# DMA transposes for the last five input blocks and for the MLP norm of a decoder layer, with a new order of loads, banks and products between them

## The chip, the cores and the metric

The kernel runs on the eight cores of one Trainium2 chip. Each core works on its own share of the tokens and no core waits for another. The time is device microseconds of the slowest core. Five engines take part in each core: TensorE (PE in the rows) for matrix products and for transposes, VectorE (DVE), ScalarE (ACT), GpSimd (POOL) and SyncE (SP). SyncE, ScalarE and GpSimd also issue DMA transfers.

## The reference

One layer of a hybrid decoder, applied to prompt tokens and to a few new tokens per sample:

```
xn = rms_norm(h, norm_mix);  q, k, v, a, b = split(xn @ w_in);  u = a * sigmoid(b)
attn = sliding-window attention (128 keys, sinks, rotary on a quarter of each head)
conv = silu(layer_norm(causal depthwise conv of u, width 31))
h = h + concat(attn, conv) @ w_out
h = h + relu(rms_norm(h, norm_mlp) @ w_up)^2 @ w_down
y = rms_norm(h, norm_final);  also the last keys, values and u of each sequence
```

The model width is 2048, the MLP width 8192. A core holds 1280 rows: block 0 with 128 rows of context, blocks 1 to 8 with 1024 prompt rows, block 9 with 128 rows of new tokens.

## The kernel before

Every engine has its own program, written out by hand as one list of instructions that it takes in order. Semaphores tie the lists together: `e.wait_ge(s, n)` holds the engine, and all that stands behind on its list, until `s` has counted to `n`. A DMA adds 16 to its semaphore when it has landed.

**First projections.** A block of x (128 rows by 2048, float32) is loaded into one of four buffers `xs`. ScalarE squares and sums it (`act_x_block`, L842), VectorE scales it into bf16 (`dve_norm`, L1104) and counts `s_xn`. TensorE transposes the block in 16 pieces of 128x128 into four PSUM banks (`pe_norm_tr`, L429), and VectorE and ScalarE copy two banks each to `xT` (`dve_norm_ev`, `act_norm_ev`). Then `pe_qkv_proj` (L442) makes 28 products of 16 matmuls, items 0 to 9 being the keys and values of blocks 0 to 9, the rest the queries of blocks 1 to 9 in two halves. After each product ScalarE copies it (`act_qkv_copy`), VectorE rotates it (`dve_rope`), TensorE transposes it (`pe_qkv_tr`, L476) and ScalarE stores it (`act_qkv_ev`).

**Middle stage.** `MID` is a list of gates and values (two products of 16 matmuls each for eight channel groups c and three row groups tg), convolution parts (`pe_conv`, L515, three per channel group, g = 0, 1, 2) and half steps of attention, h1 (scores) and h2 (transpose of probabilities, transpose of outputs `pe_otr` L600, values). TensorE and VectorE walk the same list. The convolution writes PSUM bank 3 for the first seven channel groups, and its parts g = 1 and 2 wait until `dve_y` (L1228) has emptied that bank. The shifted copies `MT` which it reads are made by DMAs, 16 for each channel group, on SP's queue and, for the last group, half of them on ScalarE's.

**Output projection.** `pe_out` (L647) makes 72 products of 8 matmuls. The first 36 use the attention, the last 36 the convolution. VectorE adds each to the residual `h` (`dve_out`, L1373), which is loaded from x again by DMAs (`sp_h`, L1666): column group 0 in two parts (semaphores `d_h[0]` and `d_h[4]`), the others in one each. A row names the line of the instruction, a few lines below the head of its function. Four PSUM banks are in turn, so product i waits for addition i - 4. Between the products stand the last convolution parts and six products for the layer norm (`pe_ln`), and VectorE's parts of that norm are placed by the table `LN_DVE`. In the last 18 products the two last column groups of each block come together, so that block after block is finished: ScalarE sums its squares (`act_sq_part`), VectorE scales block b - 1 (`dve_norm`) after the additions of block b, and TensorE transposes it to `xT2`.

**MLP.** `pe_up` (L674) makes 12 products of 16 matmuls, row group after row group (blocks 1 to 3, 4 to 6, 7 to 9), four for each, and the first four wait until all 72 additions are done (`s_oh` 72). The rest of the layer, from `pe_up9` on, is one unbroken stream of TensorE products with seven products in place of eight for most of the up projection. GpSimd's list loads all weights (`pool_load_w`), each when the buffer's last reader is done.

Of the kernel before, what the change touches and what calls it, by code (L numbers as in the profile page):

```python
# [20 lines left out]
def build_nc():  # L21
# [36 lines left out]
    with es:  # L58
# [40 lines left out]
        xnb_b = xnb + [alloc("xnb2b", [128, D], BF16)]  # L99
        sqscr = [alloc("sqscr%d" % i, [128, 512], BF16) for i in range(2)]  # L100
# [183 lines left out]
        d_y = sem("d_y")  # L284

# [108 lines left out]

        def Hview(ut):
            return ut[:, 1056:1664].rearrange("p (s j) -> p s j", j=38)
# [10 lines left out]
        LN_PE = {7 + 2 * j: (j // 2, j % 2) for j in range(6)}  # L407
        LN_DVE = {11: [("v", 0, 0)], 14: [("v", 1, 0)], 18: [("v", 2, 0)]}
        for j in range(12):
            LN_DVE.setdefault(11 + 2 * j, []).append(("c" if j < 6 else "s", (j % 6) // 2, j % 2))  # L410

# [30 lines left out]
        def pe_qkv_proj(e, qi, k0=0, k1=16):  # L442
# [43 lines left out]
        def pe_gate(e, c, tg):  # L486
# [4 lines left out]
            if i >= 2:  # L491
                e.wait_ge(s_u, i - 1)
            else:
# [9 lines left out]
        def pe_value(e, c, tg):  # L503
# [3 lines left out]
            if i >= 1:  # L507
                e.wait_ge(s_sig, i)
            o = (c % 2) * 128
            for kc in range(16):  # L510
# [30 lines left out]
        def pe_scores(e, a):  # L541
# [3 lines left out]
            else:  # L545
                e.wait_ge(s_evd, 20)
                e.wait_ge(s_eva, 20)
# [167 lines left out]
        def pe_pair(e, s_, ft, j):  # L715
# [5 lines left out]
            else:  # L721
                e.wait_ge(s_ur, 12)
                e.wait_ge(s_evd, evd_after(18))
                e.wait_ge(s_eva, eva_after(18))
# [56 lines left out]
        def pe_program(e):  # L781
# [5 lines left out]
            for i in range(nq + 3):  # L787
                if i == 2:
# [5 lines left out]
                if i < 10:  # L794
# [9 lines left out]
            for what, c, tg in MID:  # L804
                if what == "g":
# [99 lines left out]
        def act_gate(e, c, tg):  # L905
# [5 lines left out]
            else:  # L911
                e.wait_ge(s_tr, 40)
                e.wait_ge(s_xn, 10)
# [98 lines left out]

        def act_w0(e, q):
# [3 lines left out]
        def act_program(e):  # L1017
# [855 lines left out]
```

## Time and profile before

| | us |
|---|---|
| median of 3 runs (lowest, highest) | 1484.56 (1482.52, 1487.12) |
| the profiled execution, slowest core | 1482.5 |
| its span, core 7 (all cores) | 1481.0 (1472.8 to 1481.0) |
| first projections, to the last query transpose | about 143 |
| middle stage | 143 to 369 |
| output projection | 369 to 523 |
| up projection of the first quarter of the MLP's first columns | 523 to 558 |

The span runs from the first to the last instruction of the core, and the run's time lies 1.5 us above it. A row of the timeline gives the start, the time, the engine, the line, the operation, what it writes and reads, the shape, and how many alike were merged; a bracket gives the idle time ahead of it and what ended it. A row of the waits gives a total, a count and the longest. SPq, ACTq and POOL rows with DMA_DIRECT2D are the issuing of a transfer, not its movement.

### The profile page before, as it was taken

To read this page: it belongs to the slowest core of one execution; us is meant where nothing else is said; L and a number is where in the kernel's file an instruction comes from. 1 tells how busy PE (TensorE), PEld (TensorE's weight loads), DVE (VectorE), ACT (ScalarE), POOL (GpSimd) and SP (SyncE) were. 2 spreads that over 40 slices of the span, in tenths; PEclk is the share of its full clock that TensorE was granted. 3 is DMA by queue.
4 is the path that set the end of the run, shared out by engine and by line. 5 is a ranking of instruction groups with operands and counts; after the bars stand their busy time and mean duration, and the time that the engine had idled before them with its cause. 6 is when DMAs were issued, how large, how long until landed. Compare 5 with 4: busy or idle time off the path is not lost.

```text
span 1481.0 us, 24482 instructions; the slowest of 8 cores (1472.8 to 1481.0 us)
## 1 busy us (share of the span) xinstructions
PE 1431.1 (97%) x8280; PEld 691.0 (47%) x8280; DVE 781.2 (53%) x1442; ACT 336.6 (23%) x730; POOL 81.5 (6%) x85
## 2 busy tenths in 40 slices
PE   5999999999899999999999999999999999999997
PEld 3544545555344454444444444444444444444443
DVE  4722677777285765445445445445435435534556
ACT  4722322322354531011002002002101101100245
POOL 0010000000000000000000000000000000000042
PEclk9999999999999999999999999999999999999999
DMA  9985572835953336564354346334533543345346
GB/s 281 202 129 71 95 109 59 147 73 105 295 152 58 58 58 126 84 126 97 65 90 74 58 62 110 58 57 76 95 58 57 91 80 58 57 82 89 58 101 240
DMA packets 95912, 149.59 MB, mean 101 GB/s; under 512 B 4273, under 2 KB 59313, under 8 KB 93393
## 3 DMA queue, kind: packets, MB, share of 16 engines
q0 software_dynamic: 76048, 91.85, 39.4%
q1 hardware_dynamic: 19090, 54.80, 12.1%
q8 instruction: 73, 1.20, 0.3%
q10 hardware_dynamic: 656, 1.38, 0.3%
q14 instruction: 45, 0.37, 0.1%
HBM read 215.61 MB, written 15.99 MB: 156 GB/s over the span
## 4 chain that ended last, share of the span: by engine, by line
PE 90%; DMA 3%; DVE 3%; issue 2%; ACT 1%; SPq 1%; DVEq 0%; ACTq 0%
PE pb L777 25%; PE pb L712 19%; PE sc L777 8%; PE pb L670 8%; PE pb L456 6%; PE sc L712 5%; PE pb L499 4%; PE pb L511 4%; PE pb L696 3%; PE pb L684 2%; DMA xs<-xin 1%; DMA h<-xin 1%; PE pb L537 1%; SPq L1663 1%; PE sc L439 1%
## 5 line engine op out<-in xcount | busy, mean ns | idle before, releaser
L777 PE MATMUL pb<-W,AM 128*128 128x512 bf16 x1728 | 384.7, 379 | 0.0
L777 PEld LDWEIGHTS pb<-W,AM 128*128 128x128 bf16 x1728 | 169.1, 98 | 203.9
L1477 DVE TENSOR_TENSOR h<-h,pb 128x512 f32<-128x512 f32 x216 | 148.5, 687 | 201.2 <-PE pb L777 201.1
L777 PE MATMUL sc<-W,AM 128*128 128x512 bf16 x576 | 136.1, 379 | 0.0
L969 ACT ACTIVATE r<-pb 128x512 f32<-128x512 f32 x15 | 9.0, 597 | 478.0 <-PE pb L696 478.0
L712 PE MATMUL pb<-xT,TB 128*128 128x512 bf16 x480 | 113.4, 379 | 0.0
L456 PE MATMUL pb<-W,xT 128*128 128x512 bf16 x416 | 94.0, 379 | 1.3 <-ACT xT L868 1.0
L777 PEld LDWEIGHTS sc<-W,AM 128*128 128x128 bf16 x576 | 56.4, 98 | 68.0
L1477 DVE TENSOR_TENSOR h<-h,sc 128x512 f32<-128x512 f32 x72 | 49.5, 688 | 67.5 <-PE sc L777 67.5
L712 PE MATMUL pb<-xT,W 128*128 128x512 bf16 x360 | 85.0, 379 | 0.0
L712 PE MATMUL pb<-SA,TB 128*128 128x512 bf16 x360 | 85.0, 379 | 0.0
L1385 DVE TENSOR_TENSOR h<-h,pb 128x512 f32<-128x512 f32 x72 | 49.0, 685 | 51.1 <-PE pb L670 40.2
L712 PEld LDWEIGHTS pb<-xT,TB 128*128 128x128 bf16 x480 | 47.0, 98 | 56.6
L499 PE MATMUL pb<-xT,W 128*128 128x384 bf16 (+1 forms) x384 | 71.9, 343 | 0.9 <-ACT QT L899 0.9
L670 PE MATMUL pb<-W,QT 128*128 128x512 bf16 x288 | 66.1, 389 | 5.5 <-DVE h L1385 5.4
L924 ACT ACTIVATE Pb<-sc,negm 128x128 bf16<-128x128 f32 (+1 forms) x144 | 42.9, 380 | 114.6 <-DVE negm L1279 108.8
L511 PE MATMUL pb<-xT,W 128*128 128x384 bf16 (+1 forms) x384 | 68.2, 331 | 0.0
L670 PE MATMUL pb<-W,ATc 128*128 128x512 bf16 x288 | 63.3, 379 | 0.2
L1425 DVE TENSOR_TENSOR TB<-W 128x1024 bf16<-128x1024 bf16 x60 | 41.2, 687 | 39.2 <-PE pb L712 29.3
L996 ACT ACTIVATE R<-pb 128x512 f32<-128x512 f32 x30 | 17.9, 597 | 189.0 <-PE pb L712 189.0
L456 PEld LDWEIGHTS pb<-W,xT 128*128 128x128 bf16 x416 | 39.5, 98 | 44.6 <-issue 1.9
L857 ACT ACTIVATE sqscr<-h 128x512 bf16<-128x512 f32 x72 | 45.3, 630 | 49.6 <-DVE h L1477 28.1
(190 smaller groups left out, 1628.3 us busy)
## 6 DMA issues: line engine op xcount, KB each, us to landing
W<-w_up POOLq DMA_DIRECT2D x16, 2048.0 KB, 15.4
W<-w_down POOLq DMA_DIRECT2D x16, 2048.0 KB, 14.7
MT<-UT SPq DMA_DIRECT2D x120, 104.0 KB, 2.4
xs<-xin SPq DMA_DIRECT2D x10, 1024.0 KB, 11.6
W<-w_in POOLq DMA_DIRECT2D x8, 1024.0 KB, 15.6
W<-w_out POOLq DMA_DIRECT2D x4, 2048.0 KB, 16.8
y<-h SPq DMA_DIRECT2D x8, 1024.0 KB, 4.7
h<-xin SPq DMA_DIRECT2D x3, 2304.0 KB, 13.9
```

The source lines that it names most:

```text
L456: ins = e.matmul(PB[k][:], xT[:, kc, b * 128:(b + 1) * 128], Wt[:, kc, :], start=(kc == 0), stop=(kc == 15))
L499: ins = e.matmul(PB[(2 * i) % 3][:, 0:t1_ - t0], Wt[:, kc, o:o + 128], xT[:, kc, t0:t1_], start=(kc == 0), stop=(kc == 15))
L511: ins = e.matmul(PB[(2 * i + 1) % 3][:, 0:t1_ - t0], Wt[:, kc, o:o + 128], xT[:, kc, t0:t1_], start=(kc == 0), stop=(kc == 15))
L670: ins = e.matmul(PB[OB[i]][:], lhs, Wt[:, c, (dg % 2) * 512:(dg % 2) * 512 + 512], start=(c == 0), stop=(c == 7))
L696: ins = e.matmul(PB[6][:], xT2[:, kc, 1024:1152], W[(T_MLP + ft) % 2][:, kc, :], start=(kc == 0), stop=(kc == 15))
L712: ins = e.matmul(PB[bank][:], wt[:, kc, :], act[:, kc, :], start=(first and kc == 0), stop=(kc == 7), skip_group_check=True)
L777: ins = e.matmul(PB[DB[i % 4]][:], AM[:, c, (b - 1) * 128:b * 128], Wt[:, c, (dg % 2) * 512:(dg % 2) * 512 + 512], start=(c == 0), stop=(c ...
L857: e.activation(out=scr, in_=h[:, dg, blk - 1, :], func=AF.Square, scale=float(1.0 / np.sqrt(D)), accum_out=sqp[:, 9 * (n // 36) + blk - 1, ...
L924: ins = e.activation(out=Pb[k][:, i, 0:nk], in_=S4[:, i, 0:nk], func=AF.Exp, scale=0.125, bias=negm[k][:, i:i + 1])
L1385: e.tensor_tensor(out=hv, in0=hv, in1=PB[OB[i]][:], op=ALU.add).then_inc(s_oh, 1)
L1425: e.tensor_tensor(out=TB[which][:], in0=in0[:, :, :], in1=in1[:, :, :], op=ALU.subtract).then_inc(s_T[which], 1)
L1477: e.tensor_tensor(out=hv, in0=hv, in1=PB[DB[i % 4]][:], op=ALU.add).then_inc(s_dh, 1)
```

## The change

Three things are changed.

1. For blocks 5 to 9 of x, `pe_norm_tr` and the copies from PSUM are left out. ScalarE issues a DMA transpose from the bf16 block straight to `xT` (`act_tr`), each with a semaphore of its own, and the projections of these blocks wait for it.
2. For the MLP norm all nine blocks are transposed by DMA, issued by SyncE, from five buffers in turn (`xn9`, two of them new). TensorE's nine transposes and the copies after them are left out, and `pe_up` waits for the transposes of its row group.
3. Order. The first gate product stands ahead of the last query transpose. The convolution's part g = 2 writes another PSUM bank. The second part of column group 0 of `h` is issued before the last shifted copies, and GpSimd's load of output weight tile 8 waits until that part has landed. The last convolution parts stand after product 6 of the output projection, where they stood after product 5, and the layer norm's pieces two products later.

```diff
@@ tiles and semaphores
+        xnq = [alloc("xnq%d" % i, [128, D], BF16, at=offs["QT"] + i * D * 2) for i in range(2)]
+        xn9 = [xnb_b[1], xnb_b[2], xnq[0], xnq[1], xnb_b[0], xnb_b[1], xnb_b[2], xnq[0], xnb_b[0]]
+        FREE9 = {5: 0, 6: 1, 7: 2, 8: 4}
...
+        def conv_bank(c, g):
+            if c == 7:
+                return PB[(4, 5, 4)[g]]
+            return PB[3] if g < 2 else PB[1] if c < 6 else PB[2]
...
-        LN_PE = {7 + 2 * j: (j // 2, j % 2) for j in range(6)}
-        LN_DVE = {11: [("v", 0, 0)], 14: [("v", 1, 0)], 18: [("v", 2, 0)]}
+        LN_PE = {9 + 2 * j: (j // 2, j % 2) for j in range(6)}
+        LN_DVE = {13: [("v", 0, 0)], 16: [("v", 1, 0)], 20: [("v", 2, 0)]}
@@ pe_qkv_proj
-            if ti == 2:
+            if ti == 2 and b < 5:
                 e.wait_ge(s_evd, 2 * (b + 1))
                 e.wait_ge(s_eva, 2 * (b + 1))
+            elif ti == 2:
+                e.wait_ge(d_tx[b - 5], 16)
@@ pe_gate
+            elif i == 0:
+                e.wait_ge(s_qc, qc_after[-2])
+                e.wait_ge(s_rm, 2 * (nq - 1))
@@ pe_value
+            if i % 3 == 0 and i >= 6:
+                e.wait_ge(s_y, i - 3)
@@ pe_conv
-            bank, dg = PB[(4, 5, 4)[g] if c == 7 else 3], diag[c % 2]
+            bank, dg = conv_bank(c, g), diag[c % 2]
-            if c < 7:
+            if c < 6 and g == 2:
+                e.wait_ge(s_sig, 3 * c + 6)
+            elif c == 6 and g == 2:
+                e.wait_ge(s_u, 24)
+            elif c < 7:
@@ pe_up
-            e.wait_ge(s_evd, evd_after(9 + 3 * (tg + 1)))
-            e.wait_ge(s_eva, eva_after(9 + 3 * (tg + 1)))
+            for i in range(3 * tg, 3 * tg + 3):
+                e.wait_ge(d_tr[i], 16)
@@ pe_program
             for i in range(nq + 3):
+                if i == nq + 2:
+                    pe_gate(e, 0, 0)
...
-                if i < 10:
+                if i < 5:
                     pe_norm_tr(e, i, xnb_a[i % 3])
...
-                if i == 5:
+                if i == 6:
                     for g in range(3):
                         pe_conv(e, 7, g)
                 if i in LN_PE:
                     pe_ln(e, *LN_PE[i])
-                dg, b = OUT[i]
-                if i >= 54 and dg == 3 and b >= 3:
-                    pe_norm_tr(e, 10 + b - 3, xnb_b[(b - 2) % 3])
             for q in range(12):
                 pe_up(e, q)
-                if q in (1, 2):
-                    pe_norm_tr(e, 16 + q, xnb_b[(7 + q) % 3])
@@ act_x_block
-            if b >= 3:
+            if b >= 8:
+                e.wait_ge(d_tx[b - 8], 16)
+            elif b >= 3:
                 e.wait_ge(s_tr, 4 * (b - 2))
@@ ScalarE
+        def act_tr(e, n):
+            e.wait_ge(s_xn, n + 1)
+            e.dma_start_transpose(out=xT[:, :, n * 128:(n + 1) * 128], in_=xnb_a[n % 3][:]).then_inc(d_tx[n - 5], 16)
@@ act_program
             for j in range(6, nq + 6):
                 if j - 4 < nq:
                     act_qkv_copy(e, j - 4)
-                if j <= 11:
-                    act_norm_ev(e, j - 2, xT, j - 2)
+                if j <= 10:
+                    act_tr(e, j - 1)
+                if j == 6:
+                    act_norm_ev(e, 4, xT, 4)
                 if j < 10:
                     act_x_block(e, j)
                 act_qkv_ev(e, j - 6)
@@ dve_program
-                if i >= 54 and dg == 3 and b >= 4:
-                    dve_norm_ev(e, 10 + b - 4, xT2, b - 4)
...
-                        elif b >= 5:
-                            e.wait_ge(s_tr, 4 * (10 + b - 4))
-                        dve_norm(e, 10 + b - 2, hb(b - 1), xnb_b[(b - 1) % 3][:].rearrange(
+                        elif b - 2 in FREE9:
+                            e.wait_ge(d_tr[FREE9[b - 2]], 16)
+                        dve_norm(e, 10 + b - 2, hb(b - 1), xn9[b - 2][:].rearrange(
@@ pool_program
             for t in range(7, len(wtiles)):
+                if t == 8:
+                    e.wait_ge(d_h[4], 16)
                 pool_load_w(e, t)
@@ sp_program
             sp_h(e, 0, 1, 5, d_h[0])
+            sp_h(e, 0, 5, 10, d_h[4])
             sp_shift(e, 7, (0, 1))
-            sp_h(e, 0, 5, 10, d_h[4])
             sp_h(e, 1, 1, 10, d_h[1])
...
+            for k in range(5):
+                e.wait_ge(d_tx[k], 16)
+            for i in range(9):
+                e.wait_ge(s_xn, 11 + i)
+                e.dma_start_transpose(out=xT2[:, :, i * 128:(i + 1) * 128],
+                                      in_=xn9[i][:]).then_inc(d_tr[i], 16)
```

## Rows read from the trace of the kernel before

**Rows 1.** The page: busy us, share of the span, instructions of each engine.

```profile
PE 1431.1 (97%) x8280; PEld 691.0 (47%) x8280; DVE 781.2 (53%) x1442; ACT 336.6 (23%) x730; POOL 81.5 (6%) x85
```

**Rows 2.** TensorE's waits over the span: total, times, longest.

```profile
PE pb L537 <- DVE yT L1237: 8.8, 7, 2.5
```

**Rows 3.** Timeline of TensorE in the first projections.

```profile
53.16 0.61 PE L439 MATMUL sc<-ident,xnb 128*128 128x128 bf16 x8
...
54.05 3.62 PE L456 MATMUL pb<-W,xT 128*128 128x512 bf16 x16
...
70.99 3.62 PE L456 MATMUL pb<-W,xT 128*128 128x512 bf16 x16
```

**Rows 4.** Timeline of VectorE, blocks 5 and 6.

```profile
45.16 2.35 DVE L1109 SCALAR_TENSOR_TENSOR xnb2a<-xs,stat,gbc 128x2048 bf16<-128x2048 f32 x1
...
49.30 2.35 DVE L1109 SCALAR_TENSOR_TENSOR xnb<-xs,stat,gbc 128x2048 bf16<-128x2048 f32 x1
```

**Rows 5.** Timeline of ScalarE, the copy of block 4 and block 6.

```profile
46.15 0.59 ACT L868 ACTIVATE xT<-pb 128x512 bf16<-128x512 bf16 x1
...
48.73 0.20 ACT L850 ACTIVATE stat<-stat 128x1 f32<-128x1 f32 x1
```

**Rows 6.** Timeline of the issuing of transfers by ScalarE.

```profile
366.52 5.51 ACTq L1010 DMA_DIRECT2D MT<-UT  x8
```

**Rows 7.** Timeline of the issuing of transfers by SyncE.

```profile
10.40 2.89 SPq L1682 DMA_DIRECT2D snk<-sinks  x1
...
375.86 19.92 SPq L1703 DMA_DIRECT2D ncs<-uo  x16
```

**Rows 8.** DMA issues on the page: KB each, median us to landing.

```profile
MT<-UT SPq DMA_DIRECT2D x120, 104.0 KB, 2.4
xs<-xin SPq DMA_DIRECT2D x10, 1024.0 KB, 11.6
...
y<-h SPq DMA_DIRECT2D x8, 1024.0 KB, 4.7
```

**Rows 9.** Timeline of TensorE, last query transposes and first gate.

```profile
140.29 0.61 PE L483 MATMUL pb<-ident,qb 128*128 128x128 bf16 x8
...
143.84 4.44 PE L499 MATMUL pb<-xT,W 128*128 128x384 bf16 x16 [0.95 <-ACT QT L899]
148.21 0.23 PE L562 MATMUL sc<-KT,QT 64*128 64x128 bf16 x1
```

**Rows 10.** Timeline of TensorE around a convolution part g = 2.

```profile
339.43 0.67 PE L537 MATMUL pb<-MT,diag 128*32 128x128 bf16 x32 [1.13 <-DVE yT L1237]
...
341.23 0.27 PE L606 MATMUL pb<-ident,Ob 128*128 128x128 bf16 x2 [0.48 <-DVE QT L1324]
```

**Rows 11.** Timeline of VectorE over the same stretch.

```profile
340.80 0.28 DVE L1324 COPY QT<-pb 128x256 bf16<-128x256 bf16 x1
```

**Rows 12.** Timeline of TensorE, output projection's start.

```profile
382.21 5.93 PE L670 MATMUL pb<-W,QT 128*128 128x512 bf16 x16 [5.44 <-DVE h L1385]
```

**Rows 13.** Windows: stretch, us, PE, PEld, DVE, ACT, POOL, PEclk, DMA, GB/s.

```profile
382.00:390.00 8.00, 7.79 (x52) 3.03 (x56) 1.85 (x4) 0.00 (x0) 0.00 (x0) 0.69 1.08 299
```

**Rows 14.** DMA issues from 362 to 384 us.

```profile
h<-xin SPq DMA_DIRECT2D x1, 1024.0 KB, 17.2
```

**Rows 15.** Timeline of VectorE, two MLP norms.

```profile
491.43 0.15 DVE L1107 RECIPROCAL stat<-stat 128x1 f32<-128x1 f32 x1
...
495.22 0.16 DVE L1107 RECIPROCAL stat<-stat 128x1 f32<-128x1 f32 x1
```

**Rows 16.** Timeline of TensorE, output projection's end and up projection.

```profile
452.56 41.60 PE L670 MATMUL pb<-W,ATc 128*128 128x512 bf16 x192
...
523.51 5.36 PE L684 MATMUL pb<-xT,W 128*128 128x384 bf16 x32
...
534.22 23.56 PE L684 MATMUL pb<-xT,W 128*128 128x384 bf16 x144
557.62 3.62 PE L696 MATMUL pb<-W,xT 128*128 128x512 bf16 x16
```

More of the change, by code:

```diff
@@ L284, in build_nc @@
         d_y = sem("d_y")
+        d_tx = [sem("d_tx%d" % i) for i in range(5)]
+        d_tr = [sem("d_tr%d" % i) for i in range(9)]
         wtiles = [("qkv", i) for i in (2, 0, 1)] + [("ab", i) for i in range(4)] + [("oa", 0), ("oa", 1), ("oc", 0), ("oc", 1)]
@@ L406, in build_nc @@
         OB = [(6, 2, 3, 7)[i % 4] if i < 36 else i % 4 for i in range(72)]
-        LN_PE = {7 + 2 * j: (j // 2, j % 2) for j in range(6)}
-        LN_DVE = {11: [("v", 0, 0)], 14: [("v", 1, 0)], 18: [("v", 2, 0)]}
+        LN_PE = {9 + 2 * j: (j // 2, j % 2) for j in range(6)}
+        LN_DVE = {13: [("v", 0, 0)], 16: [("v", 1, 0)], 20: [("v", 2, 0)]}
         for j in range(12):
-            LN_DVE.setdefault(11 + 2 * j, []).append(("c" if j < 6 else "s", (j % 6) // 2, j % 2))
+            LN_DVE.setdefault(13 + 2 * j, []).append(("c" if j < 6 else "s", (j % 6) // 2, j % 2))
         def dve_groups(n):
@@ L508, in pe_value @@
                 e.wait_ge(s_sig, i)
+            if i % 3 == 0 and i >= 6:
+                e.wait_ge(s_y, i - 3)
             o = (c % 2) * 128
+            if i == 0:
+                e.wait_ge(s_qc, qc_after[-1])
+                e.wait_ge(s_rm, 2 * nq)
             for kc in range(16):
@@ L545, in pe_scores @@
             else:
-                e.wait_ge(s_evd, 20)
-                e.wait_ge(s_eva, 20)
                 e.wait_ge(s_qe, nq)
@@ L804, in pe_program @@
             for what, c, tg in MID:
-                if what == "g":
+                if (what, c, tg) == ("g", 0, 0):
+                    continue
+                elif what == "g":
                     pe_gate(e, c, tg)
@@ L911, in act_gate @@
             else:
-                e.wait_ge(s_tr, 40)
-                e.wait_ge(s_xn, 10)
+                e.wait_ge(s_tr, 20)
+                for k in range(5):
+                    e.wait_ge(d_tx[k], 16)
             e.activation(out=sig[i % 2][:, 0:n], in_=PB[(2 * i) % 3][:, 0:n], func=AF.Tanh,
@@ L1065, in act_program @@
                 dg, b = OUT[i]
-                if dg == 2 and b >= 4:
-                    act_norm_ev(e, 10 + b - 4, xT2, b - 4)
                 e.wait_ge(s_oh, i + 1)
@@ L1071, in act_program @@
                     act_sqrt(e, 10 + b - 1, 20 + 2 * b)
-            act_norm_ev(e, 16, xT2, 6)
             for n in range(12):
@@ L1077, in act_program @@
                 e.activation(out=rtmp[n % 2][:], in_=PB[n % 4][:, 0:384], func=AF.Relu).then_inc(s_ur, 1)
-                if n in (1, 2):
-                    act_norm_ev(e, 16 + n, xT2, 6 + n)
             for s_ in range(NCH):
@@ L1193, in dve_diag @@
                 e.wait_ge(s_pat, 2)
-                e.wait_ge(s_tr, 40)
+                e.wait_ge(s_tr, 20)
+                for k in range(5):
+                    e.wait_ge(d_tx[k], 16)
             if c >= 2:
@@ L1228, in dve_y @@
         def dve_y(e, c, g):
-            bank, n = PB[(4, 5, 4)[g] if c == 7 else 3], 512 if g < 2 else 128
+            bank, n = conv_bank(c, g), 512 if g < 2 else 128
             e.wait_ge(s_cm, 3 * c + g + 1)
@@ L1395, in dve_S @@
                 if half_ == 0:
-                    e.wait_ge(s_evd, evd_after(17))
-                    e.wait_ge(s_eva, eva_after(17))
+                    for i in range(8):
+                        e.wait_ge(d_tr[i], 16)
                 ins = e.tensor_tensor(out=SA[0][:, r, :], in0=A21[:, r, :], in1=A22[:, r, :], op=ALU.add)
@@ L1420, in dve_T @@
             else:
-                e.wait_ge(s_tr, 76)
+                for i in range(9):
+                    e.wait_ge(d_tr[i], 16)
             if which == 3:
@@ L1496, in dve_program @@
                 dve_rope(e, j - 4)
-                if j <= 11:
-                    dve_norm_ev(e, j - 2, xT, j - 2)
+                if j == 6:
+                    dve_norm_ev(e, 4, xT, 4)
                 if j < 10:
@@ L1515, in dve_program @@
             for i in range(72):
-                if i == 4:
+                if i == 5:
                     dve_y(e, 7, 0)
-                elif i == 5:
                     dve_y(e, 7, 1)
@@ L1535, in dve_program @@
                             e.wait_ge(d_gbc, 16)
-                        elif b >= 5:
-                            e.wait_ge(s_tr, 4 * (10 + b - 4))
-                        dve_norm(e, 10 + b - 2, hb(b - 1), xnb_b[(b - 1) % 3][:].rearrange(
+                        elif b - 2 in FREE9:
+                            e.wait_ge(d_tr[FREE9[b - 2]], 16)
+                        dve_norm(e, 10 + b - 2, hb(b - 1), xn9[b - 2][:].rearrange(
                             "p (d n) -> p d n", d=4), 20 + 2 * (b - 1), g4())
                     dve_ms(e, 10 + b - 1, b, 20 + 2 * b)
-            e.wait_ge(s_tr, 4 * 16)
-            dve_norm(e, 18, hb(9), xnb_b[9 % 3][:].rearrange("p (d n) -> p d n", d=4), 20 + 18, g4())
-            dve_norm_ev(e, 16, xT2, 6)
+            e.wait_ge(d_tr[FREE9[8]], 16)
+            dve_norm(e, 18, hb(9), xn9[8][:].rearrange("p (d n) -> p d n", d=4), 20 + 18, g4())
             for n in range(12):
@@ L1550, in dve_program @@
                                 op=ALU.mult).then_inc(s_ua, 1)
-                if n in (1, 2):
-                    dve_norm_ev(e, 16 + n, xT2, 6 + n)
                 if 4 <= n < 10:
@@ L1714, in sp_program @@
             e.dma_start(out=gbc[:], in_=gains_d[1].partition_broadcast(128)).then_inc(d_gbc, 16)
+            for k in range(5):
+                e.wait_ge(d_tx[k], 16)
+            for i in range(9):
+                e.wait_ge(s_xn, 11 + i)
+                e.dma_start_transpose(out=xT2[:, :, i * 128:(i + 1) * 128],
+                                      in_=xn9[i][:]).then_inc(d_tr[i], 16)
             wwait(e, T_MLP + 2)
```

2 lines of the change are left out of this document (removed).

## The prediction, made before the change was run

> **What bounds the kernel.** The page's busy times come first: TensorE is busy for 97% of the span, VectorE for 53%, ScalarE for 23% [rows 1]. So a gain must come from work taken off TensorE or from the 50 us in which it stands still, and what the change takes off the other engines is worth something only where TensorE waits for them. Then I read TensorE's waits and its timeline in the three stages that the change touches. From the up projection on there is no wait, so a shift there is kept to the end. Before it the reader is to see four places: the first projections, where five times 16 transposes stand between products without a gap [rows 3]; the change to the middle stage, with a slow first gate [rows 9]; the waits for the convolution's bank, 8.8 us in seven [rows 2]; and one pause in the output projection [rows 12]. The profiled execution took 1482.5 us for a span of 1481.0, and I make the sum against it. It equals the lowest of the three runs; their median lies 2.1 us above it. 0.3%, about what a measurement of this kernel can tell from no change, is 4.5 us.
>
> **First projections.** Removed from TensorE: 16 transposes a block, 54.05 - 53.16 = 0.89 us, five blocks, 4.5 us [rows 3]. That would be the gain if the transposed blocks came in time. They can't, by the order on ScalarE's list. Before, ScalarE squared block j without waiting for the norm of block j - 1. Now the issue of transpose j - 1 stands ahead of the square of block j and waits for that norm on VectorE; behind it wait the square, the copies of products and so TensorE. The loop goes round both engines. Block 5 is normed at 45.16 + 2.35 = 47.5 [rows 4]. ScalarE then issues (T), makes two copies of block 4 (0.6 us, then 46.15 to the end of block 6's square and root at 48.93, 2.8 us) [rows 5], and VectorE ends the norm at 51.65, 2.7 us after that root [rows 4, 5]: block 6 is normed at 47.5 + T + 0.6 + 2.8 + 2.7 = 53.6 + T. Each further turn is the square and root behind a copy that ends at 46.74 (2.2 us), the norm (2.7) and T, or 4.9 + T, where a product and its small transposes need about 3.6. Three turns bring block 9 to 68.3 + 4T, and its product starts L later, L being issue to landing. It started at 70.99 [rows 3]. So the stage changes by -2.7 + 4T + L.
>
> The trace has no DMA transpose. For T the nearest row is the other transfer from SBUF to SBUF, which ScalarE issued at 5.51 / 8 = 0.69 us each [rows 6]; SyncE's go up to 1.25 (19.92 / 16) and, with the queue full of loads, 2.9 [rows 7]. Each of these issues names at most 128 rows; a transpose cuts 128 rows into 16 pieces each, so I take the middle one, 1.25. For L, 512 KB lie between 104 KB at 2.4 us and 1 MB at 4.7, and at 11.6 where loads compete [rows 8]. Masks and two convolution histories are released by the same norm and compete with the last transpose, so I take 4.7. The stage loses -2.7 + 5.0 + 4.7 = 7.0 us. Bounds: T 0.69 and L 2.4 give +2.5, T 2.9 and L 11.6 give +20.5.
>
> The Trainium skill, VectorE: DVE Perf Modes, "The three transpose paths", gives 1309 ns for a 128x128 transpose by DMA and 390 ns on TensorE, and so speaks against moving them. In this trace 16 of TensorE's took 0.89 us [rows 3], which widens that gap; by an estimate from the page's figure a block of 16, one after the other, would take 20.9 us by DMA, and five and nine of them in sequence would put the kernel near 1,690 us. DMA: Bandwidth & Descriptors, "Latency and other measured facts", has 261 GB/s for a DMA transpose instead, an estimated 2.0 us for 512 KB, with which the sum above stands about as it is. No run here shows either.
>
> **First gate.** Query transposes end at 140.29 + 0.61 = 140.9, but the gate started at 143.84, behind the last query transpose and its copy, and took 4.44 us after that idling [rows 9], where nine products of the same shape took 23.56, 2.6 each [rows 16]. Scores began at 148.21. Moved ahead, the gate fills the wait: 140.9 + 2.6 = 143.5, then the last transpose 0.4 and ScalarE's copy with its hand-overs, some 0.8 by the old gap, so scores at 144.7. Gain 3.5; at least 2 if the copy comes later.
>
> **Convolution banks.** I cost this at nothing, though the view of waits puts 8.8 us there. Part g = 2 no longer waits for VectorE to empty bank 3 (1.13 us in the row), but the transpose of outputs right behind it waits again, 0.48 [rows 10], for a copy that VectorE ends at 341.1 [rows 11]. That copy stands on VectorE's list ahead of the emptying for g = 2, so it does not come earlier. The first wait goes into the second. Other halves look alike, and the last has the same sort of wait in the transposes of states. The new wait of the value products is for an emptying that lies a half step and a gate behind. Bounds: 0 and -8.8.
>
> **Loads of h.** TensorE paused 5.44 us for the first addition and then took 5.93 us for 16 matmuls [rows 12] that take 3.62 elsewhere [rows 3], with a granted clock of 0.69 in that stretch, between the 1.2 and 2.4 GHz levels [rows 13]: 7.8 us in all. The addition waited for 1 MB of h, 17.2 us from issue to landing [rows 14], beside GpSimd's load of a weight tile of twice that size. With that load held back until all of column group 0 is in, 1 MB needs 4.7 to 11.6 us [rows 8], so it lands 5.6 to 12.5 us sooner, and the pause was 5.44. I take 8.0 with the small waits that the later layer norm loses. The weight tile is wanted by product 18, 11 products and five of the layer norm behind the convolution, over 20 us later. The second part of h and the shifted copies now share the queue in the other order; if the last convolution waits for them, up to 4 us come back.
>
> **MLP norm.** Removed: nine blocks of transposes, 8.0 us, with small waits about 9.3. What is late next is VectorE. Without copies its period was 495.22 - 491.43 = 3.79 us a block [rows 15], where TensorE's two products take 2 x 41.60 / 24 = 3.47 [rows 16]. `pe_up` needs all 72 additions. The norm after the last of them starts at 491.43 + 7 x 3.79 = 518.0, and so can the up projection, against 523.51 [rows 16]: TensorE is done with the products at about 514.7 and idles 3.2 us. The 12 products take 31.2, so the stage ends at 549.2 where it ended at 557.62 [rows 16]: 8.4 us, less some 2.0 for a slow start after the idle time, as in the pause above. I take 6.4. The transposes hide here: issue costs SyncE only, block 3 is normed at 491.4 + 2 x 3.79 + 2.6 = 501.6 and wanted at 518, block 9 at about 524 and wanted after eight products, at 540.8, and VectorE wants the first buffer back 16 us after its norm. All of it is over 11.6 us. If that cover goes, TensorE waits.
>
> **Sum.** +7.0 - 3.5 - 0 - 8.0 - 6.4 = -10.9, 1482.5 - 10.9 = 1471.6. Three runs have their median some 2 us above such a profile; I say 1473.
>
> **Rivals.** (a) *Transposes come slowly, one after another.* Each takes S. Then block 9's product starts at 47.5 + 5S and block 9's MLP transpose lands at 494.0 + 9S, against 71.0 and 540.8. With S = 11.6, a loaded queue's time for 1 MB [rows 8], the first loses 34.5 and the up projection 57.6; less the 17.9 gained elsewhere that is +74, 1557 us. It decides from S = 6.3 on, where 8.0 + 9.9 eat the 17.9. For it: the transposes are cut into 2048 pieces each; against it: 1 MB takes 4.7 where nothing competes [rows 8]. Chance 0.12; slower.
> (b) *The ring of ScalarE and VectorE eats all.* T near 2.9 [rows 7] or a clock that falls in the gaps of 2 to 3 us between the projections (16 matmuls after a pause cost 2.3 more, four or five times): the stage loses 14 to 17, the total is -4 to -1, 1479 to 1482. For it: 4.9 + T against 3.6; against it: SyncE's issues late in the kernel hold it 1.25 us, not 2.9 [rows 7]. Chance 0.16; mostly no change.
> (c) *The ring is quick*, T 0.69, L 2.4, and no slow start at 518: +2.5 - 3.5 - 8.0 - 8.4 = -17.4, 1465. Chance 0.13.
> (d) *The bank waits were real*, 8.8 more: 1463. [rows 10] speaks against it. Chance 0.05.
> (e) *The load of h does no good*, since the shifted copies are late in its place: 4 to 8 back, 1476 to 1480. Chance 0.04.
>
> **How the numbers follow.** The forecast has 0.50. Its own range, T from 0.9 to 2 and L from 3.4 to 6, is 1470 to 1477. The 8-in-10 range reaches down to (c) and (d) and up past (b): 1462 to 1485. Faster by over 0.3%: 0.50 + 0.13 + 0.05 + 0.04 = 0.72. Within: 0.12 of (b). Slower: (a) and 0.04 of (b), 0.16.
>
> **What would show it.** In the profile after: items 5 to 9 about 5 to 7 us apart with a wait on ScalarE's queue or the DMA ahead of each; scores near 144.7 plus the loss of the first stage; waits at the output transposes of L606 as long as bank and output waits together were; no pause at product 4; the up projection starting behind the last addition with 2 to 3 us idle ahead. Gaps of over 10 us before an item or before an up product would mean (a); a first stage that gains would mean that ScalarE's order does not bind, and then my largest term has the wrong sign.

## The result and the profile after

The change made the kernel slower: 1500.62 us in the median against 1483.72 us for the kernel before on the same chip, a ratio of 1.0116 with a 95% interval from 1.0093 to 1.0139. The forecast was 1473.0 with a range up to 1485. The profiled execution took 1500.12 us for a span of 1498.6 (core 1; all cores 1487.5 to 1498.6). One of the five executions took 1606.97 us, with four cores at a granted clock near 0.9; ratios and intervals here leave such slow executions out, medians keep them.

The page's busy times show TensorE 7.4 us less busy than in [rows 1], 224 matmuls fewer, in a span 17.6 us longer. So the loss is idle time, and on top of it the 416 projection products of this shape took 101.8 us where they had taken 94.0.

```profile
PE 1423.7 (95%) x8056; PEld 680.6 (45%) x8056; DVE 773.8 (52%) x1423; ACT 318.8 (21%) x693; POOL 80.8 (5%) x85
```

TensorE's timeline shows where. These lines answer [rows 3] and the last of [rows 9]; the bracket is the idle time ahead and what ended it.

```profile
69.80 5.54 PE L468 MATMUL pb<-W,xT 128*128 128x512 bf16 x16 [15.31 <-DMA xT<-xnb2a]
...
99.29 6.14 PE L468 MATMUL pb<-W,xT 128*128 128x512 bf16 x16 [5.19 <-DMA xT<-xnb]
105.38 3.62 PE L468 MATMUL pb<-W,xT 128*128 128x512 bf16 x16
...
175.60 0.21 PE L584 MATMUL sc<-KT,QT 64*128 64x128 bf16 x1 [1.05 <-ACT QT L920]
```

Block 5's product starts at 69.80 where it started at 54.05, block 9's at 99.29 where it started at 70.99. The product behind it comes at 105.38; before it came at 74.55. That is 30.8 us lost.

The other stages came nearer to the forecast. The two profiled cores (7 before, 1 now) differ by -3.4 us from that product to the first score, by +0.3 from there to the first output product (396.74 now), by -5.0 to product 36, by -5.1 from product 36 through the up projection, and by nothing in the 923.4 us behind it. 30.8 - 3.4 + 0.3 - 5.0 - 5.1 = 17.6, which is 1498.6 - 1481.0.

What held the first projections is seen at three places. First, the issuing of transposes on ScalarE, with start and duration; [rows 6] gave 0.69 us for the other transfer from SBUF to SBUF, [rows 7] 1.25 and 2.9 for SyncE's.

```profile
45.88 1.66 ACTq L1037 DMA_TRANSPOSE xT<-xnb2a  x1
53.70 15.47 ACTq L1037 DMA_TRANSPOSE xT<-xnb  x1
74.42 3.17 ACTq L1037 DMA_TRANSPOSE xT<-xnb  x1
82.84 1.95 ACTq L1037 DMA_TRANSPOSE xT<-xnb2a  x1
90.04 1.38 ACTq L1037 DMA_TRANSPOSE xT<-xnb  x1
```

The second issue holds ScalarE, and all that stands behind it on its list, for 15.47 us. It ends at 69.17, just before the first transpose lands (69.5); that it waits for room on its queue is inferred from this. Second, GpSimd's timeline, whose load of the second weight tile was there before the change too, and the landing of these transfers (the page's form: KB each where known, median us from issue to landing).

```profile
43.53 1.33 POOL L1626 DMA_DIRECT2D W<-w_in  x1 [22.72 <-ACT xnb2a L868]
```

```profile
W<-w_in POOLq DMA_DIRECT2D x1, 2048.0 KB, 25.7
...
xT<-xnb ACTq DMA_TRANSPOSE x3, 8.9
xT<-xnb2a ACTq DMA_TRANSPOSE x2, 14.0
```

The load lies on the queues from 43.53 to about 69.2, and the first transpose, 23.6 us after its issue, lands just behind it. Third, the queues from 57 to 62 us, with packets, MB and the time that the packets took as a share of 16 engines: q0 is GpSimd's, q10 ScalarE's.

```profile
q0 software_dynamic: 747, 0.76, 89.9%
q10 hardware_dynamic: 747, 0.19, 32.5%
```

The two queues moved the same number of packets, one for one, though a weight packet holds four times as much. From 52 to 54 us SyncE's last load of x was there as well, and three queues moved equal numbers: 47 packets of x (0.39 MB), 46 of the tile, 48 of the transpose (0.01 MB). Over 46 to 69 us, GpSimd's queue moved the whole tile, in packets of 1 KB:

```profile
q0 software_dynamic: 2064, 2.10, 63.1%
```

Five transposes make 10,400 packets of 2.62 MB (experiment 3), so one makes 2080 packets of 252 bytes. Packet for packet, a transposed block of 512 KB takes as long as the whole tile.

The Trainium skill, DMA: Bandwidth & Descriptors, "Queues, rings and completion order", says that each DMA engine takes turns between the queues for which it has work, a whole packet at a time. The 747 and 747 agree.

TensorE's waits in the middle stage (total, times, longest) answer [rows 2].

```profile
PE sc L577 <- ACT Pb L946: 6.4, 6, 2.5
...
PE pb L628 <- DVE QT L1349: 4.2, 6, 1.0
...
PE sc L561 <- DMA MT<-UT: 3.7, 1, 3.7
PE pb L706 <- DVE h L1410: 3.3, 1, 3.3
...
PE pb L706 <- DMA xT<-xnb: 1.3, 1, 1.3
```

The 8.8 us for the convolution's bank are gone. In their place score products (L577) wait until ScalarE has made the probabilities before them, and the transposes of outputs (L628) wait 4.2 us where they had waited 2.6. The line of the kernel before is:

```profile
PE pb L606 <- DVE QT L1324: 2.6, 6, 0.5
```

The output projection answers [rows 12]: no pause at product 4, but one of 3.69 us for the shifted copies ahead of the last convolution.

```profile
399.13 10.52 PE L692 MATMUL pb<-W,QT 128*128 128x512 bf16 x48
413.33 4.13 PE L561 MATMUL sc<-MT,diag 128*32 128x512 bf16 x96 [3.69 <-DMA MT<-UT]
```

At the up projection ([rows 16]) TensorE starts behind the last addition with 3.30 us idle, as forecast, and then waits once for a transpose. SyncE's issues show why: one took 11.72 us beside a weight load issued at 538.14, and the next 7.82. From 550 to 555 us GpSimd's queue moved 586 packets and SyncE's 595, one for one again.

```profile
540.90 22.64 PE L706 MATMUL pb<-xT,W 128*128 128x384 bf16 x128 [3.30 <-DVE h L1410]
564.84 10.56 PE L706 MATMUL pb<-xT,W 128*128 128x384 bf16 x64 [1.30 <-DMA xT<-xnb]
```

```profile
531.99 5.68 SPq L1741 DMA_TRANSPOSE xT<-xnb  x2
539.57 11.72 SPq L1741 DMA_TRANSPOSE xT<-xnb2b  x1
```

### The profile page after: what moved, and what is told of

Read it like the earlier page. It is cut to its first block, busy times and chain, and to the rows that moved or that the text cites. A ratio compares the mean times of both kernels' runs of the same rounds, so it can differ in the third digit from the quotient of the medians.

```text
span 1498.6 us, 23943 instructions; the slowest of 8 cores (1487.5 to 1498.6 us)
## 1 busy us (share of the span) xinstructions
PE 1423.7 (95%) x8056; PEld 680.6 (45%) x8056; DVE 773.8 (52%) x1423; ACT 318.8 (21%) x693; POOL 80.8 (5%) x85
## 4 chain that ended last, share of the span: by engine, by line
PE 86%; DMA 4%; DVE 3%; SPq 2%; ACTq 2%; issue 1%; ACT 1%; DVEq 0%
PE pb L797 25%; PE pb L734 19%; PE sc L797 8%; PE pb L692 7%; PE sc L734 5%; PE pb L468 5%; PE pb L514 4%; PE pb L531 4%; PE pb L718 3%; ACTq L1037 1%; DMA MT<-UT 1%; DMA xs<-xin 1%; SPq L1741 1%; PE pb L561 1%; DMA xT<-xnb 1%
## 5 line engine op out<-in xcount | busy, mean ns | idle before, releaser
L468 PE MATMUL pb<-W,xT 128*128 128x512 bf16 x416 | 101.8, 402 | 29.2 <-DMA xT<-xnb2a 15.3
L946 ACT ACTIVATE Pb<-sc,negm 128x128 bf16<-128x128 f32 (+1 forms) x144 | 42.8, 380 | 114.1 <-DVE negm L1304 110.3
L1018 ACT ACTIVATE R<-pb 128x512 f32<-128x512 f32 x30 | 17.9, 598 | 189.3 <-PE pb L734 189.3
## 6 DMA issues: line engine op xcount, KB each, us to landing
W<-w_up POOLq DMA_DIRECT2D x16, 2048.0 KB, 15.9
```

The source lines that it names most:

```text
L468: ins = e.matmul(PB[k][:], xT[:, kc, b * 128:(b + 1) * 128], Wt[:, kc, :], start=(kc == 0), stop=(kc == 15))
L946: ins = e.activation(out=Pb[k][:, i, 0:nk], in_=S4[:, i, 0:nk], func=AF.Exp, scale=0.125, bias=negm[k][:, i:i + 1])
```

## The experiments

Each ratio is to the kernel before, run in the same series on the same chip. Three theories of the loss in the first projections: T1, the transposes are held up by GpSimd's loads, and ScalarE is held at the issue until they move; T2, the ring of ScalarE and VectorE that the prediction described is the cost; T3, a DMA transpose is slow by itself. "Block 9" below is the start of its product, 70.99 before and 99.29 with the change.

**1. Blocks 5 to 9 on TensorE again, parts 2 and 3 kept.**

```diff
-                if i < 5:
+                if i < 10:
                     pe_norm_tr(e, i, xnb_a[i % 3])
...
-                if j <= 10:
-                    act_tr(e, j - 1)
-                if j == 6:
-                    act_norm_ev(e, 4, xT, 4)
+                if j <= 11:
+                    act_norm_ev(e, j - 2, xT, j - 2)
...
```

> The change with blocks 5 to 9 of x transposed on TensorE again, all the rest kept. If the first projections alone carry the loss (item 10 started at 105.4 us where it started at 74.6 before) and the rest gains what its stages show (3.4 at the gate, 5.0 in the output projection, 5.1 in the up projection), this kernel is 13 to 14 us faster than before, near 1470. If DMA transposes for the MLP norm, too, only move the loss, it is within 5 us of before.

Measured: 1476.68 us, before 1482.33, ratio 0.9954 [0.9930, 0.9977]. The stage recovers (block 9 at 70.75), but the gain of 5.7 us is less than half of what was expected. TensorE's timeline of the slowest core, 3, and the issues of GpSimd and SyncE there show that the up projection now waits much longer:

```profile
527.79 23.43 PE L704 MATMUL pb<-xT,W 128*128 128x384 bf16 x128 [7.82 <-DMA xT<-xnb]
```

```profile
502.77 15.93 SPq L1730 DMA_TRANSPOSE xT<-xnb  x2
518.79 8.55 SPq L1730 DMA_TRANSPOSE xT<-xnb2b  x1
```

```profile
503.84 1.14 POOL L1617 DMA_DIRECT2D W<-w_up  x1 [29.94 <-PE pb L690]
```

Cores 3 and 6 need 10 to 12 us more for the up stage than the 32.9 of the change, the six others at most 3.2 more. The same meeting of transposes and a weight load stands here.

**2. Part 1 alone, on the kernel before.**

```diff
-                if i < 10:
+                if i < 5:
                     pe_norm_tr(e, i, xnb_a[i % 3])
...
-                if j <= 11:
-                    act_norm_ev(e, j - 2, xT, j - 2)
+                if j <= 10:
+                    act_tr(e, j - 1)
+                if j == 6:
+                    act_norm_ev(e, 4, xT, 4)
...
```

> The kernel before with the first part alone: blocks 5 to 9 by DMA transposes issued by ScalarE. If this part carries the loss: 28 to 32 us slower than before, near 1513. If the loss needs the other parts as well (the two streams of transposes, the order of loads): less than 15 us slower.

Measured: 1511.68 us, ratio 1.0200 [1.0179, 1.0220], 29 us slower. Block 9 at 98.17. The loss belongs to part 1 alone.

**3. The change, with the second weight tile held until the five transposes have landed** (tells T1 from T2 and T3).

```diff
             e.wait_ge(s_w0[1], 1)
+            for k in range(5):
+                e.wait_ge(d_tx[k], 16)
             pool_load_w(e, 1)
```

> The change with GpSimd's load of the second projection weight tile held until all five transposes have landed. Theory 1, the transposes starve beside that load: the first lands within 7 us of its issue in place of 24, the second issue holds ScalarE under 4 us in place of 15.5, and item 9 starts near 80 in place of 99; the weights then come late, item 10 near 98, so the time gains only some 5 to 8 us on the change. Theory 2, ScalarE's order is the cost: item 9 comes only 5 us sooner or less. Theory 3, a transpose takes 15 to 24 us by itself: no change to items 5 to 9, and the time is worse by the late weights.

Measured: 1503.12 us, ratio 1.0142 [1.0113, 1.0170]. The time did not fall by the 5 to 8 us that were expected: the held tile is now itself late, product 10 starting at 101.56 and not near 98, and on this core the up projection took 43.0 us, as on two cores of experiment 1. TensorE's timeline and the second issue:

```profile
55.24 3.61 PE L468 MATMUL pb<-W,xT 128*128 128x512 bf16 x16 [2.68 <-DMA xT<-xnb2a]
...
80.69 3.61 PE L468 MATMUL pb<-W,xT 128*128 128x512 bf16 x16 [0.57 <-ACT qb L904]
101.56 5.54 PE L468 MATMUL pb<-W,xT 128*128 128x512 bf16 x16 [17.14 <-DMA W<-w_in]
```

```profile
53.46 2.14 ACTq L1037 DMA_TRANSPOSE xT<-xnb  x1
```

The landing of the first transpose and of the second:

```profile
xT<-xnb2a ACTq DMA_TRANSPOSE x1, 9.2
...
xT<-xnb ACTq DMA_TRANSPOSE x1, 4.4
```

From 46 to 82 us ScalarE's queue moved these packets:

```profile
q10 hardware_dynamic: 10400, 2.62, 42.5%
```

The issue that took 15.47 us takes 2.14. The first transpose lands in 9.2 us, over the 7 expected, beside the last load of x; the four behind it land in 4.3 to 5.0. Block 9 starts at 80.69: T1 holds, and it was worth 18.6 us of block 9's 28.3. Not all of that is the tile's: masks and histories stand behind it on GpSimd's list and were held with it. The four issues ahead of block 9's gave back 13.8 us (22.25 in sum, now 8.46), the last landing 4.6 (9.25, now 4.63): beside the masks and histories that transpose landed in 8.9 us, without them in 4.3. 9.7 us remain.

**4. The change, the transposes issued by SyncE behind the loads of x** (T2).

```diff
-                if j <= 10:
-                    act_tr(e, j - 1)
...
+            for n in range(5, 10):
+                act_tr(e, n)
             e.wait_ge(s_ra, ra_after[8])
```

> The change with the five transposes issued by SyncE, behind its loads of x, so that ScalarE is never held. Theory 1: item 5 still starts near 69, since the transfer itself is starved, and items 6 to 9 follow faster, item 9 near 86 to 90; the time gains 10 to 13 us on the change and stays slower than before. Theory 2: item 5 near 55 and item 9 near 75, the time falls below that of before.

Measured: 1493.50 us, ratio 1.0077 [1.0055, 1.0099]. Block 5 stays late (68.10, after 17.23 us of waiting for its transpose), and block 9 starts at 88.65, inside the 86 to 90 of T1. The gain on the change is 7.1 us, less than the 10 to 13 expected; on the profiled core the up projection took 42.8 us where the change's had 34.3. SyncE is held as ScalarE was, 12.91 us at the first issue, but nothing of the ring waits behind it.

**5. Both causes taken away: SyncE issues, and the weight tile comes after.** The diffs of experiments 3 and 4 together.

> The change with both suspected causes taken away in the first projections: SyncE issues the five transposes behind the loads of x, and the second weight tile is loaded only when all five have landed. If the weight load (T1) and ScalarE's list (T2) are the whole loss, the norms of VectorE come every 4.1 us again, a transpose lands 4 to 7 us behind its norm, product 5 starts near 55 and product 9 near 70 to 73, as in the kernel before (70.99); product 10 then waits for the late weight tile, near 92 to 96, and the whole takes about 1490 to 1495. If a transpose by DMA costs something of its own besides (T3), product 9 starts at 78 or later.

Measured, in one execution: 1488.27 us, a little below the 1490 to 1495 expected. TensorE's timeline:

```profile
56.23 3.61 PE L468 MATMUL pb<-W,xT 128*128 128x512 bf16 x16 [3.49 <-DMA xT<-xnb2a]
...
70.49 3.62 PE L468 MATMUL pb<-W,xT 128*128 128x512 bf16 x16
...
91.90 5.44 PE L468 MATMUL pb<-W,xT 128*128 128x512 bf16 x16 [17.68 <-DMA W<-w_in]
```

Block 9 starts at 70.49, 0.5 us earlier than in the kernel before; over the eight cores it starts at 68.8 to 73.1, before at 68.3 to 71.0. T1 and T2 are the whole loss and T3 falls; the ring is the difference to experiment 3, 80.69 - 70.49 = 10.2 us. The 17.68 us behind it are the price of the held tile, which takes some 20 us to land with nothing to hide it. A place for its load that serves both was not tried.

**6. Experiment 1, and the second up tile held until the nine MLP transposes have landed.**

```diff
                 if t == 8:
                     e.wait_ge(d_h[4], 16)
+                if t == 12:
+                    for i in range(9):
+                        e.wait_ge(d_tr[i], 16)
                 pool_load_w(e, t)
```

> The kernel of the first experiment (blocks 5 to 9 transposed on TensorE again, MLP norm by DMA and the new orders kept), and besides GpSimd's load of the second up tile held until all nine DMA transposes of the MLP norm have landed. There the slowest core waited 7.8 us for a transpose ahead of its up products, and the other cores between nothing and 1.3 us. If the transposes starve beside a weight load (T1), the wait for the transposes falls below 1 us on every core, each transpose lands in 4 to 7 us, the spans of the cores draw together near 1462 to 1468 and the ratio to the kernel before is near 0.989. The held tile lands some 20 us after about 526, so near 547, and is wanted near 554. If DMA transposes are slow by themselves (T3), they come every 3.8 us here too, the wait stays and the time stays near 1476.

Measured: 1472.24 us, before 1483.41, ratio 0.9927 [0.9909, 0.9944]. No up product of any core waits for a transpose, and on the slowest core the last three issues took 1.9 to 2.7 us; T1 holds at a second place. Cores 2 and 3 wait 1.0 and 2.5 us for the held tile instead. The ratio falls short of the expected 0.989: in the profiled execution two cores now lose 10 us behind the up stage (see 9). By the times alone experiment 6 is not told from experiment 1, whose interval overlaps its own; the up stages tell them apart.

**7. Experiment 6, with the shifted copies ahead of the second part of h, as before the change.**

```diff
             sp_h(e, 0, 1, 5, d_h[0])
-            sp_h(e, 0, 5, 10, d_h[4])
             sp_shift(e, 7, (0, 1))
+            sp_h(e, 0, 5, 10, d_h[4])
```

> The kernel of the experiment before it, with the second part of column group 0 of h issued behind the last shifted copies again, as before the change; the weight tile still waits for that part. If the last convolution's wait for its shifted copies (3.7 us in the change, 1.6 in the first experiment) is the price of putting h ahead of them, it falls to under 1 us, and what it gives back is taken in part by the later second part of h and the later weight tile: 0 to 2 us faster than the kernel beside it. If the order of these two does not matter, the wait stays as it is and the times agree.

Measured: 1468.45 us, ratio 0.9899 [0.9885, 0.9912]. The last convolution, which waited 0.8 to 2.5 us on the cores of experiment 6, no longer waits, and on seven of the eight cores no product waits for h (core 1 waits 1.8 us). The 3.8 us gained are more than the 0 to 2 expected; the output stage shows 3.2 of them in the table below. On the profiled core:

```profile
367.64 10.52 PE L690 MATMUL pb<-W,QT 128*128 128x512 bf16 x48
378.09 4.24 PE L559 MATMUL sc<-MT,diag 128*32 128x512 bf16 x96
```

**8. Experiment 6, with part g = 2 of the convolution in bank 3 again.**

```diff
-            return PB[3] if g < 2 else PB[1] if c < 6 else PB[2]
+            return PB[3]
...
```

> The kernel with the held up tile, with part g = 2 of the convolution in bank 3 again, as before the change. My prediction gave the banks nothing: the waits of line 537 come back, some 8 us in seven, the waits for probabilities and outputs that stand in their place shrink by the same amount, and the two kernels agree within 2 us. If those bank waits were real (rival d), this kernel is 6 to 9 us slower than the one beside it.

Measured: 1469.14 us, ratio 0.9904 [0.9891, 0.9916], 3.1 us faster than experiment 6, where 2 were allowed for. That difference says little, since two cores of experiment 6 lost their 10 us behind the up stage and none did here; the middle stage decides. TensorE's waits have the bank's 8.8 us back, and the wait for outputs (4.0 in experiment 6) is smaller:

```profile
PE pb L553 <- DVE yT L1247: 8.8, 7, 2.5
...
PE pb L620 <- DVE QT L1334: 2.6, 6, 0.5
```

From the first score to the first output product the median core takes 221.7 us, 220.6 in experiment 6, and the cores spread over some 3 us in both. The wait for probabilities, 6.0 us in experiment 6, is not among the longer waits here. Rival (d) asked for 6 to 9 us and falls.

**9. Experiment 7, with SyncE's copy of old values (1.9 MB) held until the next up tile has landed.** In experiment 7 four cores lost 6 to 7 us behind the up stage, on VectorE's wait for a weight tile:

```profile
657.05 0.69 DVE L1442 TENSOR_TENSOR TB<-W 128x1024 bf16<-128x1024 bf16 x1 [10.12 <-DMA W<-w_up]
```

There the copy was issued at 620.58 and the tile at 629.58.

```diff
-            wwait(e, T_MLP + 4)
+            wwait(e, T_MLP + 5)
             e.dma_start(out=nvs_o[:, 0:120, :], in_=cv_raw[:, 8:128, :]).then_inc(d_raw, 16)
```

> The kernel with the shifted copies first, and besides SyncE's copy of old values to the output (1.9 MB) held until the next up tile has landed, where it stood one tile earlier. With the copy in its old place four cores of that kernel spent 930 us behind the first up stage and four 923.5, since the second tile of the next quarter landed 27 us after its issue and VectorE waited 10.1 us for it. If the copy is what that tile competes with, all cores take 923 to 925 us there, the slowest core is at 1462 to 1467 and the ratio to the kernel before is near 0.987. If it is something else, such as the traffic of the neighbouring cores, three or four cores stay 6 us longer and the time stays near 1468.

Measured: 1464.42 us, before 1482.08, ratio 0.9880 [0.9865, 0.9895], the fastest version, all cores between 1460.3 and 1463.0. Its interval still overlaps that of experiment 7, so the wait itself has to tell. The same addition waits 1.84 us:

```profile
649.63 0.69 DVE L1442 TENSOR_TENSOR TB<-W 128x1024 bf16<-128x1024 bf16 x1 [1.84 <-DMA W<-w_up]
```

In the profiles of experiments 1 and 8 no core lost this time with the copy in its old place; why it met the tile in some runs only stays open.

**10. Part 3 alone on the kernel before** (shifted copies first), to part the MLP norm from the orders. The diff is that of part 3, without its change to `sp_h`.

> The kernel before with part 3 of the change alone (first gate ahead of the last query transpose, the bank for g = 2, GpSimd's weight tile behind the second part of h, last convolution behind product 6; the shifted copies stand ahead of the second part of h as before). By the prediction's terms: gate 3.5 and loads of h 8.0, less the layer norm's later start, so 1472 to 1476 and a ratio near 0.994; from first output product to first up product some 145 to 148 us, where the kernel before takes 153 and the kernel with both parts 140. If the MLP norm's transposes do nothing by themselves (that is, if what part 2 saves is only what the orders save), this kernel is as fast as the one with both, at 1466 to 1469.

Measured: 1471.28 us, ratio 0.9928 [0.9914, 0.9942], 0.7 us below the expected range. From the first output product to the first up product it takes 145.8 us, inside the 145 to 148 expected, so the orders alone don't reach the 140.4 of experiment 9.

**11. Experiment 9 without GpSimd's wait for h.**

```diff
-                if t == 8:
-                    e.wait_ge(d_h[4], 16)
```

> The kernel with the later copy, but GpSimd's load of output weight tile 8 no longer waits for the second part of h. If the wait for h at product 4 came from that load beside it (the same contention as in the first projections), the pause comes back: 4 to 6 us ahead of product 4, 16 slow matmuls behind it, from first output to first up product some 147 to 149 us in place of 140, the whole 5 to 8 us slower than the kernel beside it. If the later place of the convolution is what took the pause away, the two agree.

Measured: 1472.85 us, ratio 0.9938 [0.9925, 0.9952], 8.4 us slower than experiment 9, a little over the 5 to 8 expected. The output stage takes 147.6 us in place of 140.4. TensorE and the landing of h's first part beside the load, 7.0 us in experiment 9:

```profile
377.67 6.68 PE L690 MATMUL pb<-W,QT 128*128 128x512 bf16 x24 [4.92 <-DVE h L1401]
```

```profile
h<-xin SPq DMA_DIRECT2D x1, 1024.0 KB, 16.8
```

The stages side by side, each the median over the eight cores of the profiled execution, in us, between the first score, first output product, first up product and the first product of the stream behind it:

| kernel | to first score | middle | output | up | rest |
|---|---|---|---|---|---|
| before | 147.3 | 220.3 | 153.2 | 34.1 | 923.4 |
| the change | 173.2 | 220.8 | 142.4 | 32.9 | 923.3 |
| 1 | 143.8 | 220.3 | 143.4 | 34.9 | 923.3 |
| 2 (part 1 alone) | 174.9 | 220.7 | 153.5 | 33.7 | 923.3 |
| 3 (tile after) | 173.5 | 220.7 | 143.2 | 33.0 | 923.3 |
| 4 (SyncE issues) | 164.1 | 220.6 | 143.0 | 33.4 | 923.1 |
| 5 (SyncE, tile after) | 163.5 | 220.8 | 142.8 | 32.9 | 923.1 |
| 6 (up tile held) | 143.3 | 220.6 | 143.7 | 32.9 | 924.2 |
| 7 (shifts first) | 144.2 | 220.4 | 140.5 | 32.9 | 927.0 |
| 8 (one bank) | 143.4 | 221.7 | 142.4 | 32.9 | 923.4 |
| 9 (copy later) | 143.1 | 220.7 | 140.4 | 32.9 | 923.8 |
| 10 (orders alone) | 143.1 | 220.2 | 145.8 | 34.1 | 923.5 |
| 11 (no hold) | 143.2 | 221.5 | 147.6 | 32.9 | 923.4 |

## Why the prediction was wrong, step by step

**First projections, +7.0 forecast, +30.8 measured: the step that failed.** The ring was right: without the issues its turns took 6.16, 5.25, 5.25 and 5.25 us where I had 6.1 and three times 4.9. So was the formula: -2.7, plus the issues of the four transposes in the ring, plus the landing of the last. With the measured numbers it is -2.7 + (1.66 + 15.47 + 3.17 + 1.95) + (99.29 - 90.04) = 28.8, and block 9 came 28.3 later. In experiment 3, -2.7 + (1.61 + 2.14 + 2.92 + 1.79) + (80.69 - 76.06) = 10.4 against 9.7. What failed were T, the issue, and L, the landing beside other loads. I took both as constants from rows of other transfers [rows 6 to 8], by their bytes, and named the masks and histories as the only traffic beside them. The second weight tile, which GpSimd loads from 43.5 to 69 us, was in the trace and not in my sum. T was not a constant but held a wait for the queue: the four terms that I put at 5.0 us measured 22.25, 15.47 of it in one issue, so even my upper bound of +20.5 was no bound. L was 9.25 where I had 4.7. Without other loads 4.7 would have been right (4.3 to 5.0 in experiment 3); the masks and histories, which I had named, doubled it. Another 2.5 us came from block 9's slow product after a pause (6.14 against 3.62), the effect that rival (b) counted. Without the weight load, T was 2.1 on average (experiment 3) where I had 1.25.

**Rival (a)** had the right sign and the wrong mechanism. Transposes do not take 11.6 us each, one after another: without other loads they land in 4.3 to 5.0 us. My test for it, gaps of over 10 us before an item, was met by one gap of 15.31 that had another cause; experiment 3, without GpSimd's load beside them, told them apart. The ring of rival (b) is real and was worth 10.2 us, but the forecast already held its mechanism.

**What the pages gave.** The Trainium skill, VectorE: DVE Perf Modes, "The three transpose paths", led by 1309 ns a piece to an estimated 20.9 us for a block. The runs differ: 16 pieces landed in 4.3 to 5.0 us without other loads (experiment 3), and the 23.6 us beside the tile came from sharing. The 261 GB/s of the Trainium skill, DMA: Bandwidth & Descriptors, "Latency and other measured facts", led to an estimated 2.0 us, which fell short of the same 4.3 to 5.0.

**First gate, -3.5:** from the product behind block 9's to the first score it was 148.21 - 74.55 = 73.66 and is 175.60 - 105.38 = 70.22, so -3.4. Right.

**Convolution banks, 0:** +0.3 in the change, and experiment 8 cost nothing when it took them back. The number was right and the mechanism in part. A wait taken away here does come back behind it, but not where I had said: my sign for it, output transposes that wait as long as both waits together (8.8 and 2.6), was not met. They went from 2.6 to 4.2, and the larger share came at the score products (6.4 us at L577), which wait for ScalarE's probabilities and which the prediction had not named.

**Loads of h, -8.0:** -5.0 in the change. The pause went away as forecast, and experiment 11 shows that the weight load beside h had made it. But 3.69 us came back as the wait for the shifted copies. That was rival (e), with the "up to 4 us" that the step had named; it came true beside the forecast rather than instead of it. With the old order (experiment 10) the output stage gains 153.2 - 145.8 = 7.4.

**MLP norm, -6.4:** -5.1 in the change. VectorE's period was 517.94 - 514.14 = 3.80 as read from [rows 15], the idle time 3.30 against 3.2, and up products ran slowly at the start. The cover failed at one place: the step had asked that all be over 11.6 us, and beside the weight load one transpose took 19.9 us from issue to landing, its issue 11.72 and the next 7.82, so that the last row group waited 1.30. In experiment 1 the same meeting cost up to 11.6 us on a core. Experiment 9 less experiment 10 gives the step without that: 5.4 in the output stage and 1.2 in the up stage, 6.6.

So the three later terms, together -17.9, come near what experiment 9 measures: 1482.08 - 1464.42 = 17.7. But that kernel is not the one predicted: part 1 is left out, and three meetings on the queues are removed.

## What to carry to other kernels

Before a transfer is moved to the DMA queues, list every load that is in flight in its window, those of other engines' lists too, and count packets, not only bytes: a transpose of many small packets that shares the engines with a load of large ones can take the load's time (23.6 us beside a load of 25.7). An issue is no fixed cost (1.3 to 15.5 us here on ScalarE): while it lasts it holds the issuing engine's whole list, so a transfer that may queue belongs on an engine with nothing urgent behind it. To hold a competing load until the urgent transfers have landed paid wherever that load had slack (experiments 6, 9 and 11), and only moved the wait where it had none (experiments 3 and 5).

## What the runs showed of the hardware

A DMA transpose of 128x2048 bf16 from SBUF to SBUF made 2080 packets of 252 bytes. With no other load on the queues it held ScalarE 1.3 to 2.9 us and landed in 4.3 to 5.0 (experiment 3, the last four). Beside the last load of x it landed in 9.2 (experiment 3) and held SyncE, whose own queue that load was on, 6.1 us (experiment 5). Beside a 2 MB weight load it held ScalarE up to 15.5 us and SyncE up to 15.9 for two. Queues that had work at the same time moved equal numbers of packets (747 and 747 in 5 us), so the load's queue moved 0.76 MB and the transposes' 0.19. Without the load the transposes moved 2106 packets in 3 us (52 to 55 us of experiment 3). Plain loads met in the same way: 1 MB of h landed in 7.0 us with the weight load held back (experiment 9) and in 16.8 beside it (experiment 11).
